# Mix stage of a hybrid conv/recurrence layer: gate matmuls one unit later, x_b copied ahead of the recurrence, the first scan behind the next block's gate operands

### What is the reference?

```python
def hybrid_mixer(h, ...):
    proj = h @ w_in
    b_a, c_a, v_a, x_b, g_b, u_a, u_b = jnp.split(proj, SPLITS, axis=-1)
    y_a = b_a * causal_dwconv(c_a * v_a, conv_a_w, conv_a_b)          # 3 taps
    x_b = causal_dwconv(x_b, conv_b_w, conv_b_b)                      # 4 taps
    y_b = rg_lru(x_b, ...) * jax.nn.gelu(g_b)
    m = jax.nn.sigmoid(u_a) * (y_a @ w_a_out) + jax.nn.sigmoid(u_b) * (y_b @ w_b_out)
    return m @ w_o

def rg_lru(x, w_r, b_r, w_i, b_i, lam):
    r = sigmoid(block_diag_linear(x, w_r, b_r))      # the gates, 8 heads of 128
    i = sigmoid(block_diag_linear(x, w_i, b_i))
    log_a = -8.0 * r * softplus(-lam)
    a = exp(log_a)
    return chunked_linear_scan(a, sqrt(-expm1(2.0 * log_a)) * (i * x))
```

### What was edited?

TensorE issues the gates of block n - 1 behind unit 4n + 1 and no longer behind unit 4n, from n = 3 on. It waits for the copy of x_b where it waited for the first tap of the convolution. ScalarE copies x_b out of its bank ahead of the recurrence, and takes the last tap from that copy. On VectorE the scan of block 0 moves from ahead of the gate operands of block 1 (`xc_lo`, `g_lo`) to behind the split of unit 11.

```diff
 # ScalarE
-            def mix(n, after_xb, splits):
-
-                xb_bank = bank(n, 0)
+            def copy_xb(n):
+
                 act.wait_ge(unit_done, done(n, 0))
                 wait(act, xc_conv, 3 * n)
-                A(xbp[:, KB - 1:], ps[:, xb_bank, :], ACT.Copy).then_inc(xb_copied, 1)
+                A(xbp[:, KB - 1:], ps[:, bank(n, 0), :], ACT.Copy).then_inc(xb_copied, 1)
+
+            def mix(n, after_xb, splits):
+
                 wait(act, ix_ready, n)
-                A(xc[:, :], ps[:, xb_bank, :], ACT.Identity, scale=cols[:, ds(C_BW + (KB - 1) * NB + n, 1)],
+                act.wait_ge(xb_copied, n + 1)
+                A(xc[:, :], xbp[:, KB - 1:], ACT.Identity, scale=cols[:, ds(C_BW + (KB - 1) * NB + n, 1)],
                   bias=cols[:, ds(C_BB + n, 1)]).then_inc(xc_tap, 1)
...
             act.wait_ge(const_ready, 6)
+            copy_xb(0)
             mix(0, lambda: None, (8, None, 9, 10))
             act.wait_ge(sp_step, SP_STEPS + 1)
+            copy_xb(1)
             recurrence(0)
             mix(1, lambda: recurrence_root(0), (None, 11, None, None))
             with act.Fori(2, NB) as n:
+                copy_xb(n)
                 split_hi(4 * n + RING, 0)
                 recurrence(n - 1)
 # VectorE, mix(n, after_conv, splits)
-                after_conv()
+                if not first:
+                    after_conv()
                 dve.wait_ge(xc_hi_ready, n + 1)
...
                 if splits[1] is not None:
                     split_lo(splits[1], splits[1] % RING if isinstance(n, int) else 1)
+                if first:
+
+                    after_conv()
                 dve.wait_ge(ca_tap, n + 1)
 # TensorE
             def mix(n):
-                pe.wait_ge(xc_tap, n)
+                pe.wait_ge(xb_copied, n)
                 column_unit(4 * n, 0, ht_hi, ht_lo, 0)
-                gates(n - 1)
                 pe.wait_ge(c_copied, n)
                 column_unit(4 * n + 1, 1, ht_hi, ht_lo, 1)
+                gates(n - 1)
                 pe.wait_ge(cv_ready, n)
...
-            pe.wait_ge(xc_tap, 1)
+            pe.wait_ge(xb_copied, 1)
             column_unit(8, 0, ht_hi, ht_lo, 0)
...
-            pe.wait_ge(xc_tap, 2)
+            pe.wait_ge(xb_copied, 2)
             column_unit(11, 3, ht_hi, ht_lo, 3)
...
-            gate(0, (xc_tap, c_copied, cv_ready, ya_f32), NB, lambda: gates(NB - 1), lambda: None)
+            gate(0, (xb_copied, c_copied, cv_ready, ya_f32), NB, lambda: gates(NB - 1), lambda: None)
```

### Where does the old version spend its time?

How to read it: one execution, slowest core, us unless ns; L and a number is a source line. 1 busy time by engine, 2 the same in 40 slices (tenths; PEclk the granted TensorE clock), 3 DMA queues, 4 the chain that set the end, 5 groups by cost and what they waited for, 6 DMA issues and landing times.

```text
span 824.2 us, 12511 instructions
## 1 busy us (share of the span) xinstructions
PE 815.0 (99%) x4292; PEld 704.3 (85%) x4292; DVE 507.1 (62%) x672; ACT 440.4 (53%) x655; POOL 29.1 (4%) x30
## 2 busy tenths in 40 slices
PE   8999999999999999999999999999999999999997
PEld 8887888888888888888888899999999888888885
DVE  4776666665585655665784688777776533333335
ACT  6557777776664443444243657666676632233332
POOL 1640000000000000000000000000000000000000
PEclk8999999999999999999999999999999999999999
DMA  9951433326096666676437031333333423322302
GB/s 320 348 159 33 118 109 108 107 78 182 26 271 190 201 188 178 193 204 178 128 127 231 1 103 52 103 102 102 103 109 119 155 103 102 99 82 99 102 1 102
DMA packets 132895, 109.52 MB, mean 133 GB/s; under 512 B 4460, under 2 KB 117252, under 8 KB 132868
## 3 DMA queue, kind: packets, MB, share of 16 engines
q1 hardware_dynamic: 132772, 109.12, 44.3%
q10 hardware_dynamic: 64, 0.02, 0.0%
q0 software_dynamic: 32, 0.02, 0.0%
HBM read 107.04 MB, written 2.10 MB: 132 GB/s over the span
## 4 chain that ended last, share of the span: by engine, by line
PE 94%; DVE 2%; ACT 1%; DMA 1%; issue 1%; SPq 0%; ACTq 0%; DVEq 0%
PE ps L438 31%; PE ps L439 30%; PE ps L440 30%; PE ps L1488 1%; DMA graw<-in_w_gate_i_dram 1%; PE ps L1509 0%; DMA erows<-in_b_mod_dram 0%; PE ps L1653 0%; PE ps L1496 0%; DVE sp L1075 0%; PE ps L1522 0%; DVE w_lo L1143 0%; PE ps L1625 0%; PE ps L1626 0%; PE ps L1535 0%
## 5 line engine op out<-in xcount | busy, mean ns | idle before, releaser
L438 PE MATMUL ps<-ht_hi,w_hi 128*128 128x512 f32 x448 | 175.5, 392 | 0.0
L439 PE MATMUL ps<-ht_lo,w_hi 128*128 128x512 f32 x448 | 174.7, 390 | 0.0
L440 PE MATMUL ps<-ht_hi,w_lo 128*128 128x512 f32 x448 | 174.4, 389 | 0.0
L1051 DVE TENSOR_TENSOR w_lo<-raw,w_hi 128x1024 fp32r<-128x1024 f32 x100 | 121.9, 1223 | 57.0 <-ACT w_hi L653 55.1
L653 ACT ACTIVATE w_hi<-raw 128x1024 fp32r<-128x1024 f32 x96 | 100.4, 1050 | 32.6 <-PE ps L440 30.9
L438 PEld LDWEIGHTS ps<-ht_hi,w_hi 128*128 128x128 f32 x448 | 84.3, 188 | 18.7 <-issue 1.0
L438 PE MATMUL ps<-w_hi,hd_hi 128*128 128x512 f32 x256 | 99.6, 389 | 0.0
L439 PE MATMUL ps<-w_lo,hd_hi 128*128 128x512 f32 x256 | 99.6, 389 | 0.0
L440 PE MATMUL ps<-w_hi,hd_lo 128*128 128x512 f32 x256 | 99.6, 389 | 0.0
L440 PEld LDWEIGHTS ps<-ht_hi,w_lo 128*128 128x128 f32 x448 | 84.3, 188 | 17.8
L439 PEld LDWEIGHTS ps<-ht_lo,w_hi 128*128 128x128 f32 x448 | 84.3, 188 | 17.1
(11 more groups left out here) (234 smaller groups left out, 1504.0 us busy)
## 6 DMA issues: line engine op xcount, KB each, us to landing
raw<-in_w_in_dram SPq DMA_DIRECT2D x48, 512.0 KB, 4.8
modraw<-in_w_mod_dram SPq DMA_DIRECT2D x32, 512.0 KB, 4.0
raw<-in_w_mlp_down_dram SPq DMA_DIRECT2D x32, 512.0 KB, 3.3
up_raw<-in_w_mlp_up_dram SPq DMA_DIRECT2D x56, 256.0 KB, 3.5
mod_raw<-in_w_mod_dram SPq DMA_DIRECT2D x32, 256.0 KB, 7.3
xs<-in_x_dram SPq DMA_DIRECT2D x8, 512.0 KB, 5.7
raw<-in_w_a_out_dram SPq DMA_DIRECT2D x8, 512.0 KB, 5.3
raw<-in_w_b_out_dram SPq DMA_DIRECT2D x8, 512.0 KB, 5.6
```

The costliest lines, as they stand in the source:

```text
L438: nc.tensor.matmul(dst, l_hi, r_hi, start=first, stop=False, skip_group_check=chained)
L439: nc.tensor.matmul(dst, l_hi, r_lo, start=False, stop=False, skip_group_check=chained)
L440: return nc.tensor.matmul(dst, l_lo, r_hi, start=False, stop=last, skip_group_check=chained)
L1051: V.tensor_tensor(w_lo[:, slot, :], raw[:, slot, :], f(w_hi[:, slot, :]), ALU.subtract).then_inc(w_lo_ready, 1)
```

### How fast was the old version?

| | |
|---|---|
| time, median of 3 | 826.83 us (826.06 to 827.29) |
| the profiled execution | 826.06 us, span 824.2 us |
| TensorE busy | 815.0 us (99%) |
| VectorE, ScalarE busy | 507.1 us (62%), 440.4 us (53%) |
| chain that ended last | PE 94%, DVE 2%, ACT 1%, DMA 1%, issue 1% |
| successive matmuls within a unit | start 0.23 us apart |
| granted TensorE clock, 88 us to 285 us | 1.00 |

### Faster or slower?

New time over old: 1.0058, so slower.

The changed kernel is slower. Five executions took 830.08 to 832.54 us, median 830.95, against 826.06 to 827.29, median 826.92, in five of the kernel before. The ratio is 1.0058, 95% interval 1.0047 to 1.0069; the two medians alone give 1.0049, which lies within it. The profiled execution took 830.08 us, with a span of 828.3 us.

What follows compares the result with a forecast made beforehand. TensorE was taken to bound the kernel, busy for 815.0 of 824.2 us. A new wait of 3.5 us less bubbles of 0.7 and 0.3 us gave +2.5 us: 829.3 us, range 827.3 to 831.3.

Steps and rivals of the forecast that it cites:

- That the gates hid the split: Unit 13, mix stage: its split is the latest input, hidden by block 2's gates; without them TensorE waits 3.5 us.
- That the moved scan makes the split later: VectorE, unit 13: the displaced scan delays block 1's ca and ya and so this split by some 1.2 us, to 102.6.
- That about 1 us is won elsewhere: Gates of blocks 1 and 2: TensorE's bubbles go, about 0.7 us for xc_lo and some 0.3 us at block 2.
- The two small losses at block 2: Gates of block 2 (99.89) and the unit behind them (101.43): some 0.3 us lost in the kernel before.
- no wait repeats in later blocks: Later blocks: the chain from gate pair to next split takes about 14 us against three units, 16 us.
- That the copy of x_b only moves: ScalarE: copying x_b early merely moves 0.5 us.
- The prediction's own way to no slowdown: Unit 13 not held, or split earlier: only the two bubbles go, 1.0 us, 825.8 us; within 0.2% had chance 0.24.
- That the sum ends with the wait: Mix stage: the sum +3.5 - 0.7 - 0.3 = +2.5 us has no term for the clock behind unit 13's wait.
- The rival, that each block got longer whatever TensorE waits for: Rival from the experiments: a cost in every block, stretch 153.5 us or more with split and c copy early; no chance given.

### Why was the prediction right in its cause and too small in its size?

**The main cause.** The change makes TensorE stand still for 3.6 to 3.7 us in front of unit 13 of the mix stage, waiting for VectorE to split that unit's weights. In the kernel before, the gates of block 2 stood in front of unit 13, and the split ended at 101.38 us, just as the unit started at 101.43. The gates were the work that filled this time. With them behind the unit, TensorE arrives at 100.2 us and the split ends at 104.01 (this execution had started 1.2 us late, which shifts both). Moving that split to the head of its block, and nothing else, brought the kernel from 830.95 us back to 826.81 us, and moving the copy of c with it to 826.41 us, beside 826.4 to 826.5 us of the kernel before, both with the gates still one unit later.

The moved scan adds to it. With the gates put back and the scan left late the kernel took 827.83 us, with the scan put back and the gates left late 827.66 us, each against 826.48 us; with both moved, 830.95 us. So each of the two moves costs by itself, as each makes TensorE meet an operand that is not ready: with the scan alone late it waited 2.07 us for the gate operand `g_lo` of block 2, with the gates alone late 1.5 us for the split of unit 13.

**That the gates hid the split: right.** The prediction took the wait as 102.6 - 99.1 = 3.5 us; the two traces of the changed kernel show 3.67 and 3.55 us of idle time, and 3.8 and 3.7 us when it is counted as the prediction did, from the time at which the unit could have started.

**That the moved scan makes the split later: right.** It was put at 1.2 us. From the split of block 0's gate weights on ScalarE to the end of the split of unit 13, 40.9 us passed in the changed kernel and 39.7 us with the scan put back, 1.2 us less.

**That about 1 us is won elsewhere: right.** The wait of block 1's gates is gone (the gates started 18.4 us after those of block 0 before, 17.7 us after). The two small losses at block 2, 0.3 us, are gone too: there the matmuls follow each other at 0.23 us, the long wait aside. That no wait repeats in later blocks was right as well; the trace has this one. So the sum holds for the first profile of the changed kernel: 3.8 - 0.7 - 0.3 = 2.8 us, and from first to last gates the mix stage took 2.8 us more, where 2.5 us had been forecast.

**That the copy of x_b only moves: right.** With it alone the kernel took 826.19 us against 826.48 us.

**The prediction's own way to no slowdown, that unit 13 was not held by its split, or that the split would move earlier with the gate operands: fell.** TensorE waited for that split in both traces, and the moved scan made it later, not earlier.

**That the sum ends with the wait: wrong.** The prediction let TensorE go on at its full pace behind the wait, and so put what the clock costs there at nothing, without a reason. This made the forecast of +2.5 us too small. The medians moved by 4.0 us, to 830.95 us, just inside the range of 827.3 to 831.3; the ratio of 1.0058 puts the time at about 831.7 us (1.0058 x 826.92), above it. In a second profile of the changed kernel the matmuls behind it started 0.43 us apart for some 3 us, at a granted clock of 0.50, and the mix stage took 157.1 us, 4.3 us above before: 2.8 us as in the first profile and 1.5 us for the clock. With the gates put back but the scan left late, a wait of 2.1 us was followed by the same fall, which cost 1.5 us as well. The first profile of the changed kernel kept its clock at 1.00, but lost 1.2 us ahead of the mix stage, so that both profiled executions came to 830.1 us by different ways. How often the fall comes in the timed executions no run shows; 826.4 to 826.9 + 2.8 + 1.5 = 830.7 to 831.2 us fits the medians of 830.76 and 830.95 us. The mean granted clock over the whole span points the same way: 0.994 on average in the nine executions of the changed kernel and 0.996 in the 43 of the kernel before that stood beside the experiments. 0.002 of 829 us is about 1.7 us, an estimate; but this mean also holds the fall in the first 24 us, so it does not prove that the loss lies behind the wait each time.

The Trainium skill, page "TensorE: Matmul & The Clock Gate", section "What's actually happening", says that a gate passes either half or all of the clock's pulses, by how busy TensorE has lately been. The traces agree on the two levels: 0.50 and 1.00, with matmul starts 0.43 and 0.23 us apart.

**The rival, that each block got longer whatever TensorE waits for: fell.** With the split of unit 13 and the copy of c put early, the only loss left in the mix stage was another wait of 1.2 us, for the split of unit 14, and the time, 826.41 us, was that of the kernel before.

**Why repairing the wait won nothing over the kernel before.** In block 2 each late input stands right behind another. With the split of unit 13 put early, TensorE waited 1.6 us for the bank that the copy of c empties; with that copy put early too, it waited 1.2 us for the split of unit 14. Taking one out of the way let the next one through, and the 1 us won at the gates went to it. Part of these waits is made by the repairs themselves: the split put early delayed the copy of c by 0.9 us, and both together the split of unit 14 by 1.4 us. Whether another order would keep the 1 us is not shown.

### What carries over to other kernels?

Before work is moved behind a unit, look what the unit's own inputs do at that time: an input that ends within 0.1 us of the unit's start is a wait that the work in front hides, though the list of waits does not name it. Where one input is late, look for the next, since the inputs here all come from the same two engines, each in a fixed order. To a new stall of a few us of a busy TensorE add what the clock may cost behind it, here 1.5 us on top of a wait of 3.6 us, and widen the range for it, as it does not come every time.

### What did the runs show of the hardware?

The fall of TensorE's clock behind one wait is not the same in each execution. One program with one wait of 3.6 to 3.7 us in the same place kept a granted clock of 1.00 in one profile and fell to 0.50 for 3 us in another. A wait of 2.07 us in a variant was followed by a fall to 0.54; waits of 1.2 to 1.6 us in three others were followed by none. The fall began 1.0 to 1.5 us after the matmuls had started again, not at the restart.

The start of the kernel varied by 1.7 us between profiles: the first matmul on `xc_lo` began between 63.4 and 65.1 us, and at 65.1 and 63.7 us in two executions of the same program. It goes with the clock ahead of it: in every profile the granted clock fell to 0.50 at some time between 14 and 24 us. Over the first 26 us it was 0.87 in the four profiles that began at 63.9 to 65.1 us and 0.93 in the four that began at 63.4 to 63.7 us. What decides how long this fall lasts was not tried.
